# Even attentions as one pipeline of 32 units of two maps, and convolution taps on GpSimd

### What is the reference?

```python
def _diff_attention(q, k, v, lam, slopes):          # 4 heads, 2 maps, values of 128 columns
        logits = jnp.einsum('bqhmd,bshmd->bhmqs', qi, k).astype(jnp.float32) * scale
        logits = logits - slopes[None, :, None, None, None] * dist.astype(jnp.float32)
        logits = jnp.where(dist >= 0, logits, -jnp.inf)
        p = jax.nn.softmax(logits, axis=-1)
        a = p[:, :, 0] - lam * p[:, :, 1]
        return jnp.einsum('bhqs,bshe->bqhe', a.astype(v.dtype), v)
    ya = _rms_norm(ya, subln_a) * (1.0 - lam_init)

def _dsa_attention(q, k, v, iq, ik, iw, slopes, topk):   # 8 heads, one k and v of 64 columns
        _, sel = lax.top_k(score, topk)
        logits = jnp.einsum('bqhd,bqkd->bhqk', qi, k_sel).astype(jnp.float32) * scale
        logits = logits - slopes[None, :, None, None] * dist.astype(jnp.float32)
        p = jax.nn.softmax(logits, axis=-1)
        return jnp.einsum('bhqk,bqkd->bqhd', p.astype(v.dtype), v_sel)
```

### Which lines change?

The two loops become one of 32 units of two maps, in 43 steps with a lag of three steps between scores and turn. In the second attention a unit is a pair of heads, tiles come in the order 3, 2, 1, 0, and the values of four head pairs are computed once per key block, with the values as the stationary operand, so that the output comes out channel-major. GpSimd multiplies the probabilities by the inverse sums and, in the first attention, adds the two maps. The root mean square of the first attention is taken for all four tiles at one place. In the convolution GpSimd takes 4 or 5 taps of each chunk, TensorE 2 or 3 fewer and VectorE 0 to 3 fewer, with one addition more. The old loops (printed above) go.

```diff
-PE_TAPS = [9, 9, 9, 9, 9, 10, 14, 15]
+PE_TAPS = [7, 7, 7, 7, 7, 7, 12, 13]
+POOL_TAPS = [4, 4, 4, 4, 4, 4, 5, 5]
...
+        pt_at = {0: (8, 10), 1: (0, 4), 2: (36, 56), 3: (0, 8)}
+        prob_tt = {i: [in_big(f"prob_tt{i}_{j}", [P, i + 1, 4, P], pt_at[i][j]) for j in range(2)] for i in range(NT)}
...
+        N_DIFF, N_UNITS, LAG = 16, 32, 3
+        ATT_STEPS = 3 * (ADA_BLOCKS - ADA_PROJ) + 1
+        DSA_TILES = [3, 2, 1, 0]
+        def att_unit(n):
+            if n < N_DIFF:
+                return True, n // 4, n % 4, P * (n // 4 + 1)
+            i = DSA_TILES[(n - N_DIFF) // 4]
+            return False, i, n % 4, P * (i + 1)
+        def dsa_turn_banks(i):
+            return ([(4, 0), (4, P * (i + 1))] if i < 2 else [(4, 0), (5, 0)])
...
+            def pool_taps(c):
+                tap = lambda k: cols[:, ROWS["dw_w"] + DC * k + c:ROWS["dw_w"] + DC * k + c + 1]
+                acc = sq[c % 2]
+                k0 = TAPS - POOL_TAPS[c]
...
+                taps_in[0] += 1
+                for k in range(k0 + 1, TAPS):
+                    part = tap_part[k % 2]
+                    pool.tensor_scalar(part[:], u_pad[:, c, k:k + S], tap(k), None, ALU.mult).then_inc(own_tap_in, 1)
+                    taps_in[0] += 1
+                    pool.wait_ge(own_tap_in, taps_in[0])
+                    ins = pool.tensor_tensor(acc[:], acc[:], part[:], ALU.add)
...
+            def attention():
+                def scale(n):
+                    diff, i, q, w = att_unit(n)
+                    e = 2 * (n % 8)
+                    p = prob[n % 3][:, :, 0:w]
+                    pool.wait_ge(r_ready, n + 1)
+                    ins = pool.tensor_tensor(p, p, pinv[:, e:e + 2].unsqueeze(2).to_broadcast([P, 2, w]), ALU.mult)
+                    if diff:
+                        ins.then_inc(p_weighed, 1)
+                        pool.wait_ge(p_weighed, n + 1)
+                        ins = pool.tensor_tensor(prob[n % 3][:, 0, 0:w], prob[n % 3][:, 0, 0:w], prob[n % 3][:, 1, 0:w], ALU.add)
+                    ins.then_inc(p_scaled, 1)
...
+                for n in range(N_UNITS):
+                    scale(n)
+                    if n in (23, 25, 27, 29):
...
+            def attention():
+                pe.wait_ge(qk_normed, 13)
+                pe.wait_ge(plain_copied, 11)
+                def scores(n):
+                    diff, i, q, w = att_unit(n)
+                    b = 2 * (n % 2)
+                    for t_ in range(2):
+                        take(b + t_, s_biased, n + 1)
+                    a, k_ = (aq, ak[:, q]) if diff else (bq, bk)
+                    for t_ in range(2):
+                        lo = HD * t_
+                        ins = pe.matmul(bank[b + t_][:, 0:w], a[lo:lo + HD, q, P * i:P * i + P], k_[lo:lo + HD, 0:w],
+                                        start=True, stop=True)
+                    ins.then_inc(s_summed, 1)
+                def turn(n):
+                    diff, i, q, w = att_unit(n)
+                    pe.wait_ge(p_scaled, n + 1)
+                    src = prob[n % 3]
+                    if diff:
+                        take(4, pt_copied, n + 1)
+                        for j in range(i + 1):
...
+                            take(b, pt_copied, n + 1)
+                        for t_, (b, at) in enumerate(places):
+                            for j in range(i + 1):
+                                ins = pe.transpose(bank[b][:, at + P * j:at + P * j + P], src[:, t_, P * j:P * j + P], ident[:])
...
+                def diff_values(n):
+                    _, i, h, w = att_unit(n)
...
+                        take(b, y_kept, i + 1)
+                    for j in range(i + 1):
+                        ins = pe.matmul(bank[b][:, at:at + P], prob_t[n % 2][:, P * j:P * j + P], av[:, j, P * h:P * h + P],
+                                        start=j == 0, stop=j == i)
...
+                def dsa_values(d):
+                    i = DSA_TILES[d]
+                    pe.wait_ge(pt_copied, N_DIFF + 4 * d + 4)
+                    take(6, y_ready, d + 1)
+                    for j in range(i + 1):
+                        for t_ in range(2):
+                            ins = pe.matmul(bank[6][HD * t_:HD * t_ + HD, :], bv[:, j, :],
+                                            prob_tt[i][t_][:, j].rearrange("p h q -> p (h q)"), start=j == 0, stop=j == i)
...
+                for s in range(ATT_STEPS):
+                    if s % 3 == 0 and s >= 3:
+                        ada_columns(ADA_PROJ + s // 3 - 1)
+                    if s < N_UNITS:
+                        scores(s)
+                    if LAG <= s < N_UNITS + LAG:
+                        turn(s - LAG)
+                    n = s - LAG - 1
+                    if 0 <= n < N_DIFF:
+                        diff_values(n)
+                    elif n < N_UNITS and n % 4 == 3 and n >= 0:
+                        dsa_values((n - N_DIFF) // 4)
+                    if s in (27, 29, 31, 33):
+                        tile_back((s - 27) // 2)
+                    if s % 3 < 2 and s // 3 < ADA_BLOCKS - ADA_PROJ:
...
+                def turned_copy(n):
+                    diff, i, q, w = att_unit(n)
...
+                    d = (n - N_DIFF) // 4
+                    act.wait_ge(pv_done, N_DIFF + d)
+                    for t_, (b, at) in enumerate(dsa_turn_banks(i)):
+                        ins = act.activation(prob_tt[i][t_][:, :, q, :], bank[b][:, at:at + w].rearrange("p (j q) -> p j q", q=P),
+                                             ACT.Copy)
...
+                def exps(n):
+                    diff, i, q, w = att_unit(n)
+                    act.wait_ge(s_least, n + 1)
+                    if n >= 3:
+                        act.wait_ge(p_turned, n - 2)
+                    for t_ in range(2):
+                        c = 2 * (n % 16) + t_
+                        act.activation(prob[n % 3][:, t_, 0:w], neg[n % 2][:, t_, 0:w], ACT.Exp, scale=-1.0,
+                                       bias=least[:, c // 16, c % 16:c % 16 + 1],
+                                       accum_out=total[:, c // 16, c % 16:c % 16 + 1]).then_inc(exp_done, 1)
...
+                    if s % 3 == 2 and s // 3 < ADA_BLOCKS - ADA_PROJ:
+                        ada_copy(ADA_PROJ + s // 3)
...
+                    if s == 22:
+                        act.wait_ge(y_kept, NT)
+                        act.activation(y_power[:], y_power[:], ACT.Sqrt, bias=eps_col[1e-6][:], scale=1.0 / P
+                                       ).then_inc(y_root, 1)
...
-                for k in range(k0 + 1, TAPS):
-                    link(dve.scalar_tensor_tensor(out=acc[:] if k < TAPS - 1 else v, in0=u_pad[:, c, k:k + S], scalar=tap(k),
+                for k in range(k0 + 1, k1):
+                    link(dve.scalar_tensor_tensor(out=acc[:] if k < k1 - 1 else v, in0=u_pad[:, c, k:k + S], scalar=tap(k),
                                                   in1=acc[:], op0=ALU.mult, op1=ALU.add))
+                dve.wait_ge(pool_taps_done, c + 1)
+                link(dve.tensor_tensor(v, sq[c % 2][:], v, ALU.add))
                 dve.wait_ge(pe_taps_done, c + 1)
                 dve.tensor_tensor(v, bank[6 + c % 2][:], v, ALU.add).then_inc(taps_done, 1)
...
+                def bias(n):
+                    diff, i, q, w = att_unit(n)
+                    dve.wait_ge(s_summed, n + 1)
+                    if n >= 2:
+                        dve.wait_ge(exp_done, 2 * (n - 1))
+                    far = dist[:, S - w:S] if diff or i == 0 else dist_sel[:, i - 1, 0:w]
+                    for t_ in range(2):
+                        ins = dve.scalar_tensor_tensor(out=neg[n % 2][:, t_, 0:w], in0=far,
+                                                       scalar=slope[diff][q if diff else 2 * q + t_],
+                                                       in1=bank[2 * (n % 2) + t_][:, 0:w], op0=ALU.mult, op1=ALU.add)
+                    ins.then_inc(s_biased, 1)
+                    dve.wait_ge(s_biased, n + 1)
+                    c = 2 * (n % 16)
+                    dve.tensor_reduce(least[:, c // 16, c % 16:c % 16 + 2], neg[n % 2][:, :, 0:w], AX_X, ALU.min
+                                      ).then_inc(s_least, 1)
+                def invert(n):
+                    diff = att_unit(n)[0]
+                    dve.wait_ge(exp_done, 2 * n + 2)
+                    c, e = 2 * (n % 16), 2 * (n % 8)
+                    ins = dve.reciprocal(pinv[:, e:e + 2], total[:, c // 16, c % 16:c % 16 + 2])
+                    if diff:
+                        link(ins)
+                        ins = dve.tensor_tensor(pinv[:, e + 1:e + 2], pinv[:, e + 1:e + 2], neg_lam[:], ALU.mult)
+                    ins.then_inc(r_ready, 1)
...
```

More of the change, by code:

```diff
@@ L268, in build @@
         ln_lo = in_big("ln_lo", [P, DC, S], 56, F32R)
-        tap_diag = [in_big(f"tap_diag{j}", [P, 16, P], 72 + 8 * j) for j in range(2)]
+        tap_part = [in_big(f"tap_part{j}", [P, S], (17, 86)[j]) for j in range(2)]
```

(121 more changed lines are left out.)

208 lines of the change are left out of this document (47 added, 161 removed).

### What does the profiler show before the change?

The page is one execution under the profiler, slowest core; times in us unless marked ns, Lnnn a source line. Parts: engine busy times, 40 slices in busy tenths (PEclk is TensorE's granted clock), DMA queues, the critical chain, the costliest instruction groups (busy, mean ns, idle before and its releaser), DMA issues.

```text
span 3018.9 us, 34831 instructions
## 1 busy us (share of the span) xinstructions
PE 2816.6 (93%) x13287; PEld 2242.2 (74%) x13287; DVE 1224.4 (41%) x1807; ACT 1085.6 (36%) x1765; POOL 1075.6 (36%) x540
## 2 busy tenths in 40 slices
PE   7995789999999888999999999999999998899998
PEld 5764456788887667888878888788888764688886
DVE  3397522322213783232123566423331389433312
ACT  3332422333323573333233555433332321433321
POOL 2311000344443222444434555444444321244442
PEclk8997755999999998999999999999999999999999
DMA  7433450232333101232322212123222220133331
GB/s 244 144 112 112 134 168 6 70 97 92 99 101 83 44 29 56 84 101 94 101 74 69 70 57 70 57 84 111 94 97 91 82 68 28 42 97 97 97 101 53
DMA packets 275968, 265.18 MB, mean 88 GB/s; under 512 B 20268, under 2 KB 274829, under 8 KB 275853
## 3 DMA queue, kind: packets, MB, share of 16 engines
q1 hardware_dynamic: 275853, 263.59, 27.6%
HBM read 261.47 MB, written 2.10 MB: 87 GB/s over the span
## 4 chain that ended last, share of the span: by engine, by line
PE 83%; DVE 11%; issue 2%; ACT 2%; POOL 0%; SPq 0%; DMA 0%; DVEq 0%; ACTq 0%
PE bank L1155 20%; PE bank L1156 19%; PE bank L1157 19%; PE bank L1255 2%; PE bank L1548 1%; PE bank L1103 1%; PE bank L885 1%; DVE bank L2278 1%; PE bank L887 1%; PE bank L886 1%; DVE score L2613 1%; PE bank L907 1%; PE bank L1264 1%; PE bank L876 1%; PE bank L1179 1%
## 5 line engine op out<-in xcount | busy, mean ns | idle before, releaser
L807 POOL TENSOR_TENSOR w_lo<-w_raw,w_hi 128x1024 fp32r<-128x1024 f32 (+1 forms) x364 | 863.7, 2383 | 1631.2 <-ACT w_hi L1800 1091.5
L1155 PE MATMUL bank<-h_hi,w_hi 128*128 128x512 f32 x1632 | 645.1, 395 | 21.3 <-DVE h_lo L2424 12.4
L1156 PE MATMUL bank<-h_lo,w_hi 128*128 128x512 f32 x1632 | 640.7, 393 | 0.0
L1157 PE MATMUL bank<-h_hi,w_lo 128*128 128x512 f32 x1632 | 640.0, 392 | 0.0
L1800 ACT ACTIVATE w_hi<-w_raw 128x1024 fp32r<-128x1024 f32 (+1 forms) x232 | 233.1, 1018 | 483.9 <-PE bank L1157 439.0
L1155 PEld LDWEIGHTS bank<-h_hi,w_hi 128*128 128x128 f32 x1632 | 310.0, 190 | 90.0 <-issue 20.6
L1156 PEld LDWEIGHTS bank<-h_lo,w_hi 128*128 128x128 f32 x1632 | 310.1, 190 | 66.2 <-issue 1.7
L1157 PEld LDWEIGHTS bank<-h_hi,w_lo 128*128 128x128 f32 x1632 | 309.9, 190 | 65.1
L1155 PE MATMUL bank<-a_hi,w_hi 128*128 128x512 f32 x704 | 273.9, 389 | 0.0
L1156 PE MATMUL bank<-a_lo,w_hi 128*128 128x512 f32 x704 | 273.9, 389 | 0.0
L1157 PE MATMUL bank<-a_hi,w_lo 128*128 128x512 f32 x704 | 273.9, 389 | 0.0
(11 more groups left out here) (362 smaller groups left out, 4547.3 us busy)
## 6 DMA issues: line engine op xcount, KB each, us to landing
ada_w<-in_ada_w_dram SPq DMA_DIRECT2D x96, 512.0 KB, 5.0
w_raw<-in_ffn_gate_dram SPq DMA_DIRECT2D x22, 1024.0 KB, 5.3
w_raw<-in_ffn_up_dram SPq DMA_DIRECT2D x22, 1024.0 KB, 5.3
w_raw<-in_ffn_w_gate_dram SPq DMA_DIRECT2D x22, 1024.0 KB, 5.3
w_raw<-in_ffn_w_up_dram SPq DMA_DIRECT2D x22, 1024.0 KB, 5.3
w_raw<-in_ffn_down_dram SPq DMA_DIRECT2D x16, 1024.0 KB, 5.0
w_raw<-in_ssm_w_in_dram SPq DMA_DIRECT2D x16, 1024.0 KB, 5.2
w_raw<-in_ffn_w_down_dram SPq DMA_DIRECT2D x16, 1024.0 KB, 5.1
```

Source lines behind the costliest of these rows:

```text
L807: pool.tensor_tensor(w_lo[parity][:, 0:nk, half], w_raw[parity][:, 0:nk, half], w_hi[parity][:, 0:nk, half].bitcast(F32), ALU.subtract).th ...
L1155: pe.matmul(dst[m][:], hi, src_hi(k0 + k), start=first and k == 0, stop=False)
L1156: pe.matmul(dst[m][:], hi, src_lo(k0 + k), start=False, stop=False)
L1157: ins = pe.matmul(dst[m][:], lo, src_hi(k0 + k), start=False, stop=last and k == nk - 1)
```

### What were the times without the change?

| what | value |
|---|---|
| median time | 3021.01 us |
| profiled execution, its own time | 3021.12 us |
| profiled execution, span | 3018.9 us |
| TensorE busy | 2816.6 us (93%) |
| VectorE, ScalarE, GpSimd busy | 1224.4, 1085.6, 1075.6 us |
| first and last exp of the even attentions start | 263.5, 506.9 us |
| VectorE, one convolution tap, 128x512 | 756 ns |
| GpSimd, tensor_tensor, 128x1024 | 2383 ns |

### What was expected?

The prediction took TensorE at a low clock to bound the even attentions. It took 58 us off there and 12 off the convolution: 3021 - 70 gives 2951 us, between 2918 and 2984 us.

### What happened to the run time?

New time over old: 0.9584, so faster.

The kernel after takes 2893.75 us (median of 4, 2885.53 to 2894.10) against 3018.29 us: ratio 0.9584, with a 95% interval of 0.9555 to 0.9613. The profiled execution took 2885.53 us, so its span is about 8 us shorter than the typical one; single executions of one kernel lie up to 35 us apart, the longer ones at a lower mean clock.

A forecast was written before the change was run, and what follows sets the result against it.

The forecast's parts named there:

- every matmul term: Even attentions: scores 22 us less, values 12, turns back 4, taken from matmul durations at the low clock, 1.2 GHz.
- the scores: Second attention: pairing the 32 single maps on two row halves halves 44 us, 22 us less.
- the values: Second attention: 80 pieces, 32 us, become 20 matmuls of 512 columns in overlapping column halves, 20 us; 12 us less.
- the turns back: Second attention: its four turns back go, 4 us less.
- a clock that stays low: Even attentions: the clock may stay low or the value halves may not overlap, which costs 20 us back.
- TensorE as the limit: Even attentions: TensorE limits at a low clock, busy for whole 15 us slices at 0.50 in the second half.
- Paired scores and value halves overlap: Second attention: two 512-key maps together take 2.06 us, one alone 2.00; value column halves are expected to overlap likewise.
- The idle time of the first attention: First half: VectorE loses the mixing to GpSimd, so most of TensorE's idle time closes, some 20 us.
- The longer chain of hand-overs as the way to slower: Attentions: units of 9 us against three steps of lag make the stage 290 us, kernel 3040; slower has chance 0.04.
- The convolution: Convolution: fewer taps on TensorE and VectorE, one VectorE addition more; 12 us less over eight chunks.
- the 1.6 us for each of the first six chunks: Convolution: two TensorE taps fewer give 1.7 us, VectorE two fewer and one addition more; about 1.6 us a chunk.

### Why was the prediction right in direction and far short in size?

**Main cause.** The kernel got 124.5 us faster (3018.29 to 2893.75 us). About half of that is TensorE's clock, and the rest is less work and fewer waits. Nearly all of it lies in the two even attentions: in the profiled executions, which are 135 us apart, they fell from 256 to 136 us. TensorE was busy there for 210 us at a mean granted clock of 0.74 and 0.52, and after the change for 117 us at 0.91 and 0.88. About 203 us at 1.2 GHz became 30, an estimated 73 to 86 of the 120 us. That pair of executions flatters the clock. Over whole executions the time at 1.2 GHz fell from 391 us on average to a typical 254. At the 0.38 us that such a microsecond costs between executions of the same kernel, up to the 0.5 us that twice the clock could save, this is 52 to 69 of the 124.5 us. The remaining 55 to 72 us are the matmuls saved, TensorE's idle time (46 to 19 us in the attentions) and 8 us in the convolution.

That parts of the change raised the clock is shown by taking them back together. With the second attention's scores on one half of the rows, its values in 64-column matmuls unit by unit, the mix on VectorE and a lag of two steps, the kernel took 2941.48 us and spent 299 to 324 us at the low clock in every execution, against 225 to 255. With one map a unit in the second attention besides, it took 2945.97 us, with 324 to 336 us at the low clock. With only the scores on one half and the values narrow it took 2921.35 us, 28 us more by the medians, where the work put back is 17 us at 2.4 GHz; its low-clock time of 244 to 299 us overlaps with that of the kernel after.

**The failed step: every matmul term was priced at the low clock, and the clock was held fixed.** The prediction took 22 us off the scores, 12 off the values and 4 off the turns back, at durations of 1.2 GHz, and 20 off the idle time of the first half: 58 in all. It named a clock that stays low as a risk of 20 us, though its terms already assumed one, and it had no term for the work that remains. In the profiled executions the second attention's scores went from 44.5 to 13.4 us of TensorE's time and its values from 36.7 to 10.7, 57 us less where 34 were forecast. A row product of the modulation, which the change does not touch, took 1.87 us at the low clock before and 1.00 after, and the same pair of scores 2.06 and 1.06. The trace of before held the hint: in the first half the clock stood at 0.73, going between both levels, and in the timeline of TensorE some row products took 1.07 us there and others 1.93.

**TensorE as the limit: right.** The Trainium skill, "TensorE: Matmul & The Clock Gate", section "What's actually happening", says that the default state is throttled and that activity releases it. The trace of the kernel before agrees in that TensorE, busy with the wide matmuls of the output projection from 525 to 540 us, ran at 1.00. But being busy was not enough here: from 480 to 495 us of the same kernel TensorE was busy for 15 of 15 us at 0.50. In a version of the new kernel with narrow scores and values spread over the units it was so again.

**Paired scores and value halves overlap: right.** A pair of 512-key maps took 1.06 us, and 8 value matmuls of 512 columns 3.61 us, 0.90 us a pair. With the scores on one half of the rows such a pair took 1.91 us, and the kernel 9 us more by the medians (2902.32 us), 15 by the ratios; the narrow values cost about the same (2902.78 us). The Trainium skill, "TensorEngine Tiling (Array Packing)", section "Key Properties", says that different tiles of the array can work in parallel; these times agree.

**The idle time of the first attention: right in size, wrong in its reason.** The prediction put some 20 us on the mix leaving VectorE. TensorE's idle time there fell from 30 us (98 less 67.9) to 6 (47 less 41.4). But the new kernel ends some of this half's work behind the window, so the 24 us are not all saved. And with the mix put back on VectorE the kernel took 2893.96 us, the same by the medians and 9 us more by the ratios, within the intervals. Before the change TensorE waited only 1.6 us for the mix, against 12.6 us for the normalised tiles and 12.3 us for the copy of the modulation's row. GpSimd is even a burden that the third step of lag hides: with two steps TensorE waited 10.7 us for it and the kernel took 2915.79 us.

**The longer chain of hand-overs as the way to slower: did not happen.** The prediction feared that units of 9 us would outlast the three steps of lag and make the stage 290 us long. With three steps it took 136 us; with two, the first attention took 60 us in place of 47.

**The convolution: 8 us, where 12 were forecast.** The mis-sized term is the 1.6 us for each of the first six chunks, read from TensorE's 1.7 us. The prediction had VectorE's side in its own words, two taps of 0.77 us fewer and one addition more, which leaves about 0.8 us. VectorE was nearly as full as TensorE before the change (busy 19.1 of 20 us from 2450 us on): it dropped 17 taps, 0.79 us from start to start, and took up 8 additions with a median of 0.78 us: 13.4 less some 6.3, about 7 us. GpSimd takes 1.57 us to multiply a tap and 1.27 us to add it.

**Not in the prediction:** the shorter stage brings the loads of the modulation's weights closer together. At its end, from 384 to 397 us, the DMA engines were busy all the time, at 337 GB/s, and the chain of waits passes through two loads of 5.30 and 5.93 us. So far this costs little, as TensorE itself waited for these weights for 1.8 us.

**What stays open.** With narrow scores and values, the mix on VectorE, two steps of lag and one map a unit together, the kernel takes 2945.97 us and the stage 192 us, 64 us short of before. So more than half of the 124.5 us is not given back by anything that was undone. What no run undid: the break between the attentions, the root, inverse and turn back at each tile's end, the order of the tiles, and the convolution's taps. The largest wait before was at the tile ends, 12.6 us. Undoing them was not tried, so which of them counts, and what kept the second attention at 0.52 where this kernel has 0.65, is not shown. Nor does any run separate which of the parts taken back together moves the clock: of the single ones, only one map a unit (0.946 to 0.950 in three of four executions, against 0.956 and more) seems to.

### What carries over to other kernels?

When a stage is bound by TensorE and its granted clock is near one half, or moves between both levels, price the change twice: once at the low clock, and once with all remaining matmuls of the stage at the high one, and let the range cover both. Look at the mean clock of every execution before reading a difference in clock from two profiles, as executions of one kernel differ in it. Look for the waits that TensorE really has (here the tile ends) before crediting the engine that becomes freer. Where work is taken from two engines that are about equally full, the smaller saving counts.

### What did the runs show of the hardware?

- TensorE busy for 15.00 of 15 us was granted 0.50 in two kernels, with scores not paired on two halves, 64-column values and turns as its work; with wide matmuls right after the stage (525 to 540 us before the change) it had 1.00.
- One version of the new kernel, with narrow scores and values spread over the units, ran at mean clocks of 0.944 to 0.957 in four executions and took 2939.08 to 2903.78 us. Over all kernels here, 1 us more at the low clock went with 0.38 us more time between executions of one kernel, less than the 0.5 us that half the clock would cost an engine that never waits.
- Two scores of 64 rows and 512 columns took 1.06 us on two halves of the rows and 1.91 us on one half, both at the high clock.
- Effects of the edits did not add up: five edits cost 59 us by the ratios, taking the pairing back alone 38.
- GpSimd multiplied a 128x512 tap in 1566 ns and added it in 1272 ns, VectorE's addition, with one input in a PSUM bank, took 691. The Trainium skill, "GPSIMD Engine Reference", section "3.1 Elementwise — side-by-side cycle accounting", states a ratio of 1.96 for a wider addition; here it is 1.84.
- VectorE's addition of GpSimd's taps took 691 to 1306 ns, median 782; its other additions of that size in the loop, which read a PSUM bank for one input where this one reads two SBUF tiles, took 691 to 693. No run tells why.
